# Second attention's value product in three products of rounded parts, the probabilities split by ScalarE and GpSimd

## The edit

The value product of the second attention becomes three float32r products into the same bank: rounded values and ones times rounded weights, remainders of the values times rounded weights (64 rows of output), and rounded values and ones times the remainders of the weights. ScalarE copies the masked `PT` to a rounded `Ph` one step later, and GpSimd subtracts `Ph` from `PT` into `Pl`. The lift in `stage_recur` stores the values as two parts: one more product with `minus` and one more ScalarE copy and store for each of the 17 tiles. GpSimd's splitting of the next head's queries is cut into 12 parts, one for each unit from the 13th of a head on. To fit into memory `PT` has 3 buffers where it had 4, the gates and outputs 2 where they had 4 and 2, the unsplit bias one where it had two, the output projection's weights are held ahead in 2 row groups and 6 late ones where it was 4 and 4, and the recurrence uses a tile `tail` of its own for part of its room.

```diff
     jobs = ([("bias", n) for n in range(2 * H)] + [("turn_uk", 0)] + [("squares", n) for n in range(len(PIECES))]
-            + [None] * 6 + [(part, n) for n in range(len(KEYS)) for part in ("high", "low")]
-            + [("values", t) for t in range(NE)])
-    spots = [(step, h, spot) for step, h in seq if step not in ("prepare", "keys", "queries") for spot in range(2)][8:]
+            + [None] * 2 + [(part, n) for n in range(len(KEYS)) for part in ("high", "low")]
...
                     sp.dma_start(KTs[z][j * P:(j + 1) * P, at:at + wd], src).then_inc(s_kst[n % 2], 16)
-                elif what == "values":
+                elif what in ("values", "values_low"):
                     rows, at = latent(n)
-                    sp.dma_start(VE[at, :], lifted_out[0:rows, n % 2, :]).then_inc(s_vst[n % 2], 16)
+                    z = what == "values_low"
+                    src = lifted_low[0:rows, n % 2] if z else lifted_high[0:rows, n % 2].bitcast(F32)
...
                         act.activation(scale[:], scale[:], ACT.Exp, scale=-0.5).then_inc(s_root, 1)
-                elif what == "values":
+                elif what in ("values", "values_low"):
                     rows = latent(n)[0]
                     if n >= 2:
-                        act.wait_ge(s_vst[n % 2], 16 * (n // 2))
-                    act.activation(lifted_out[0:rows, n % 2], pL[0:rows], ACT.Copy).then_inc(s_lx, 1)
+                        act.wait_ge(s_vst[n % 2], 32 * (n // 2))
+                    else:
+                        act.wait_ge(s_kst[n], 32 * ((len(KEYS) + 1 - n) // 2))
+                    to = lifted_low[0:rows, n % 2].bitcast(F32R) if what == "values_low" else lifted_high[0:rows, n % 2]
...
                                      skip_group_check=True)
+                elif what == "values_low":
+                    rows = latent(n)[0]
+                    last = pe.matmul(pL[0:rows], lhsT=minus[0:rows, 0:rows], rhs=lifted_high[0:rows, n % 2], start=False,
...
@@ -1865,8 +1874,9 @@
     sw = Sweep(heads, meta)
     NH, NK, U, NBL = len(heads), meta + S, len(sw.units), len(sw.blocks)
     NKT = -(-NK // P)
-    PVLAG, TAIL, SR, PR = (2, 10, 3, 3) if rel is None else (3, 11, 3, 4)
-    HALF, GATES, OUTS = QB4 // 2, 4, 4 if rel is None else 2
+    PVLAG, TAIL, SR, PR = (2, 10, 3, 3) if rel is None else (3, 11, 3, 3)
+    HALF, GATES, OUTS = (QB4 // 2, 4, 4) if rel is None else (QB4 // 2, 2, 2)
+    HR, LR, LATER = 3, 2, 13
     local_no = {h: n for n, h in enumerate(h for h in range(NH) if heads[h].local)}
     plain_no = {h: sum(1 for g in range(h) if g % NB == h % NB and not heads[g].local)
                 for h in range(NH) if not heads[h].local}
...
@@ -1880,7 +1890,11 @@
         ident_r = m.sb(n_("identr"), [P, P], F32R)
         QA, QL = ([m.sb(n_(f"{x}{b}"), [P, S], F32R) for b in range(NB)] for x in ("QA", "QL"))
         KA, KL = ([m.sb(n_(f"{x}{b}"), [P, NK], F32R) for b in range(NB)] for x in ("KA", "KL"))
-        vv = m.sb(n_("vv"), [P, NB, NKT, P])
+        if rel is None:
+            vv = m.sb(n_("vv"), [P, NB, NKT, P])
+        else:
+            vh, vl = m.sb(n_("vh"), [P, NB, NKT, P], F32R), m.sb(n_("vl"), [P, NB, NKT, HD], F32R)
+            Ph, Pl = (m.sb(n_(x), [P, r, QB4], F32R) for x, r in (("Ph", HR), ("Pl", LR)))
         PT = m.sb(n_("PT"), [P, PR, QB4])
         mxc = m.sb(n_("mxc"), [P, 2, 4, NJ + 1])
         Mx = m.sb(n_("Mx"), [P, 4 if rel is None else 1, P], F32R)
...
@@ -2213,21 +2237,31 @@
                 own_.settle()
                 gp.sem_inc(s_part, 1)
 
-            def split_queries(h):
-                b = h % NB
-                gp.wait_ge(s_rq, 32 * h)
-                if h >= NB:
-                    gp.wait_ge(s_sc, sw.head_unit0[h - NB + 1])
-                for at in PIECES:
+            def split_queries(h, part):
+                b, at = h % NB, PIECES[part % 4]
+                if part == 0:
+                    gp.wait_ge(s_rq, 32 * h)
+                    if h >= NB:
+                        gp.wait_ge(s_sc, sw.head_unit0[h - NB + 1])
+                if part < 4:
                     own_.up(gp.tensor_copy(QA[b][lower, at], rq[lower, at]))
-                own_.settle()
-                gp.sem_inc(s_part, 1)
-                for at in PIECES:
+                elif part < 8:
                     own_.up(gp.tensor_copy(QL[b][upper, at], rq[upper, at]))
-                for at in PIECES:
+                else:
                     own_.up(gp.tensor_tensor(QL[b][lower, at], rq[lower, at], QA[b][lower, at].bitcast(F32), ALU.subtract))
                 own_.settle()
-                gp.sem_inc(s_part, 1)
+                if part in (3, 11):
+                    gp.sem_inc(s_part, 1)
+
+            def rest(u):
+
+                h, j, kt = sw.units[u]
+                (c0, c1), nk = sw.columns(h, j, kt), sw.keys(j, kt)
+                gp.wait_ge(s_ph, u + 1)
+                if u >= LR:
+                    gp.wait_ge(s_pv, u - LR + 1)
+                gp.tensor_tensor(Pl[0:nk, u % LR, c0:c1], PT[0:nk, u % PR, c0:c1], Ph[0:nk, u % HR, c0:c1].bitcast(F32),
+                                 ALU.subtract).then_inc(s_pl, 1)
 
             locals_ = sorted(local_no)
             if rel is None:
...
                 load_raw(locals_[0])
-            for h in range(NH if rel is not None else 0):
-                split_bias(h)
-                if h >= 1:
-                    split_queries(h)
-                if h == 0:
-                    ones_beside_values(0)
-                    for b in range(1, NB):
-                        blank(b)
-                        ones_beside_values(b)
+            if rel is not None:
+                split_bias(0)
+                gp.wait_ge(s_bias, 2)
+                ones_beside_values(0)
+                for b in range(1, NB):
+                    blank(b)
+                    ones_beside_values(b)
+                for u in range(U):
+                    h = sw.units[u][0]
+                    ago = u - sw.head_unit0[h]
+                    rest(u)
+                    if h + 1 < NH and (ago == 0 or LATER <= ago < LATER + 12):
+                        gp.wait_ge(s_pl, u + 1)
+                    if h + 1 < NH and ago == 0:
+                        split_bias(h + 1)
+                        gp.wait_ge(s_bias, 2 * h + 4)
+                    if h + 1 < NH and LATER <= ago < LATER + 12:
+                        split_queries(h + 1, ago - LATER)
...
@@ -2350,12 +2393,23 @@
                     if j == 0:
                         if h < NB:
                             pe.wait_ge(s_ones[b], 1)
-                        pe.wait_ge(s_v[b], (32 if meta else 16) * (h // NB + 1))
+                        pe.wait_ge(s_v[b], (64 if meta else 16) * (h // NB + 1))
                 if heads[h].local and u == sw.unit0[B]:
                     n = sink_no[B]
                     pe.wait_ge(s_es, n + 1)
                     pe.matmul(pO[:, B % 2], lhsT=only[:], rhs=es[:, n % 2], start=True, stop=True)
-                pe.wait_ge(s_ex if rel is None else s_masked, u + 1)
+                if rel is not None:
+                    sums = pO[:, B % 2, c0:c1]
+                    both = vh[0:nk, b, kt, :]
+                    pe.wait_ge(s_ph, u + 1)
+                    pe.matmul(sums, lhsT=both, rhs=Ph[0:nk, u % HR, c0:c1], start=kt == 0, stop=True, skip_group_check=True)
+                    pe.matmul(sums[lower], lhsT=vl[0:nk, b, kt, :], rhs=Ph[0:nk, u % HR, c0:c1], start=False, stop=True,
+                              skip_group_check=True)
+                    pe.wait_ge(s_pl, u + 1)
+                    pe.matmul(sums, lhsT=both, rhs=Pl[0:nk, u % LR, c0:c1], start=False, stop=True, skip_group_check=True
+                              ).then_inc(s_pv, 1)
+                    return
+                pe.wait_ge(s_ex, u + 1)
                 pe.matmul(pO[:, B % 2, c0:c1], lhsT=vv[0:nk, b, kt, :], rhs=PT[0:nk, u % PR, c0:c1],
                           start=(kt == 0 and not heads[h].local), stop=(heads[h].local or u + 1 == sw.unit0[B + 1]),
                           skip_group_check=heads[h].local).then_inc(s_pv, 1)
...
@@ -2380,9 +2434,17 @@
                 (c0, c1), nk = sw.columns(h, j, kt), sw.keys(j, kt)
                 act.wait_ge(s_sc, u + 1)
                 if u >= PR:
-                    act.wait_ge(s_pv, u - PR + 1)
+                    act.wait_ge(s_pv if rel is None else s_pl, u - PR + 1)
                 act.activation(PT[0:nk, u % PR, c0:c1], pS[0:nk, u % SR, c0:c1], ACT.Exp, scale=0.125
                                ).then_inc(s_ex, 1)
+
+            def rounded(u):
+                h, j, kt = sw.units[u]
+                (c0, c1), nk = sw.columns(h, j, kt), sw.keys(j, kt)
+                act.wait_ge(s_masked, u + 1)
+                if u >= HR:
+                    act.wait_ge(s_pv, u - HR + 1)
+                act.activation(Ph[0:nk, u % HR, c0:c1], PT[0:nk, u % PR, c0:c1], ACT.Copy).then_inc(s_ph, 1)
 
             def max_rows(B):
```

(88 more changed lines are left out.)

## The program it belongs to

```python
def dsa_attention(q, c, qi, ki, wi, rel_bias, w_uk, w_uv):
    ...
        lg_s = jnp.einsum('bqhc,bqkc->bqhk', ql, c_sel).astype(jnp.float32) * scale
        ...
        lg_s = jnp.where(valid[:, :, None, :], lg_s, -jnp.inf)
        ...
        p = jax.nn.softmax(jnp.concatenate([lg_m, lg_s], axis=-1), axis=-1).astype(c.dtype)
        return (jnp.einsum('bqhm,bmc->bqhc', p[..., :N_META], c_m)
                + jnp.einsum('bqhk,bqkc->bqhc', p[..., N_META:], c_sel))
    ...
    return jnp.einsum('bthc,hcd->bthd', o_lat, w_uv).reshape(B, E, ATTN_WIDTH)
```

## The kernel as it stood

| | us |
|---|---|
| median of 3 runs | 3472.76 |
| lowest, highest | 3470.45, 3485.96 |
| the profiled execution, own time | 3470.25 |
| its span in the trace | 3468.6 |
| PE (TensorE) busy | 3195.8 |
| DVE (VectorE) busy | 2196.3 |
| ACT (ScalarE) busy | 1422.0 |
| POOL (GpSimd) busy | 918.4 |
| second attention, from about | 2700 to 3262 |
| value product `n_pO`, 704 instructions | 306.1 |
| exponential `n_PT`, 352 instructions | 177.3 |
| masking `n_PT`, 352 instructions | 222.2 |

### Its profile

How to read it: one execution, slowest core, us unless ns; L and a number is a source line. 1 busy time by engine, 2 the same in 40 slices (tenths; PEclk the granted TensorE clock), 3 DMA queues, 4 the chain that set the end, 5 groups by cost and what they waited for, 6 DMA issues and landing times. The chain is left out here.

```text
span 3468.6 us, 43493 instructions
## 1 busy us (share of the span) xinstructions
PE 3195.8 (92%) x15136; PEld 2443.3 (70%) x15136; DVE 2196.3 (63%) x4300; ACT 1422.0 (41%) x2479; POOL 918.4 (26%) x833
## 2 busy tenths in 40 slices
PE   4999999899999999988789999997897899999898
PEld 4799888666666667866568877886775566666577
DVE  7111111267777776332489998995774799999766
ACT  5000001044444444212258998342555344444454
POOL 0111111158646453000421323334222111211000
PEclk9999999999999999999899999998998899999999
DMA  5321223485565533445311345364133623322354
GB/s 212 105 82 59 85 91 115 118 170 130 127 143 120 119 86 127 149 135 207 80 40 53 95 126 166 110 171 159 73 119 114 177 63 82 83 63 57 125 155 131
DMA packets 331917, 400.80 MB, mean 116 GB/s; under 512 B 100324, under 2 KB 249188, under 8 KB 319124
## 3 DMA queue, kind: packets, MB, share of 16 engines
q1 hardware_dynamic: 261080, 303.96, 30.6%
q10 hardware_dynamic: 66784, 73.17, 7.0%
q0 software_dynamic: 3840, 20.98, 2.6%
HBM read 265.39 MB, written 132.62 MB: 115 GB/s over the span
## 5 line engine op out<-in xcount | busy, mean ns | idle before, releaser
L2359 PE MATMUL f_pO<-f_PT,f_vv 128*128 128x512 f32 (+3 forms) x944 | 375.3, 479 | 0.0
L2384 ACT ACTIVATE f_PT<-f_pS 128x512 f32<-128x512 f32 (+3 forms) x472 | 222.9, 472 | 334.1 <-PE f_pS L2327 154.0
L3038 DVE TENSOR_SCALAR_CACHE_REDUCE sharedI<-xI,TI 128x768 bf16<-128x768 f32 (+10 forms) x276 | 339.6, 1297 | 5.8 <-DVE TI L3044 5.5
L2842 PE MATMUL cbank<-hT_high,cw_hi 128*128 128x512 f32 x800 | 318.7, 398 | 19.8 <-DVE cw_lo L2997 7.1
L585 PE MATMUL p_bank<-hT_high,p_w_hi 128*128 128x512 f32 (+1 forms) x768 | 304.6, 397 | 15.8 <-DVE p_w_lo L708 15.8
L2842 PE MATMUL cbank<-hT_low,cw_hi 128*128 128x512 f32 x800 | 315.9, 395 | 0.0
L2842 PE MATMUL cbank<-hT_high,cw_lo 128*128 128x512 f32 x800 | 315.6, 394 | 0.0
L2384 ACT ACTIVATE n_PT<-n_pS 128x512 f32<-128x512 f32 (+4 forms) x352 | 177.3, 504 | 333.6 <-PE n_pS L2339 179.7
L2359 PE MATMUL n_pO<-n_PT,n_vv 128*128 128x512 f32 (+4 forms) x704 | 306.1, 516 | 0.0
L585 PE MATMUL p_bank<-hT_low,p_w_hi 128*128 128x512 f32 (+1 forms) x768 | 303.4, 395 | 0.0
L585 PE MATMUL p_bank<-hT_high,p_w_lo 128*128 128x512 f32 (+1 forms) x768 | 302.5, 394 | 0.0
(11 more groups left out here) (454 smaller groups left out, 7649.9 us busy)
## 6 DMA issues: line engine op xcount, KB each, us to landing
f_zz<-scratch_z ACTq DMA_DIRECT2D x128, 128.0 KB, 3.2
c_w_first<-in_w_in_dram SPq DMA_DIRECT2D x26, 512.0 KB, 4.3
cw_raw<-in_w_in_dram SPq DMA_DIRECT2D x25, 512.0 KB, 4.4
p_w_raw<-in_w_in_dram SPq DMA_DIRECT2D x22, 512.0 KB, 3.8
lent<-scratch_qkb POOLq DMA_DIRECT2D x40, 256.0 KB, 10.2
scratch_z<-p_stage ACTq DMA_DIRECT2D x32, 256.0 KB, 2.4
scratch_qk_high<-p_stage ACTq DMA_DIRECT2D x32, 256.0 KB, 2.5
scratch_qk_low<-p_stage_low ACTq DMA_DIRECT2D x32, 256.0 KB, 3.2
```

The lines of the kernel that those rows point to most:

```text
L2359: pe.matmul(pO[:, B % 2, c0:c1], lhsT=vv[0:nk, b, kt, :], rhs=PT[0:nk, u % PR, c0:c1], start=(kt == 0 and not heads[h].local), stop=(heads ...
L2384: act.activation(PT[0:nk, u % PR, c0:c1], pS[0:nk, u % SR, c0:c1], ACT.Exp, scale=0.125).then_inc(s_ex, 1)
L2842: last = pe.matmul(bank[:, p % RING, 0:wd], lhsT=w_part[pw][b][:, c, :], rhs=rhs, start=(c == 0 and a == 0), stop=(c == DC - 1 and a == 2))
L3038: own_.up(v.tensor_scalar(junk_v[:, own_.at % 2, 0:(i + 1) * P], scores(i), T[:, j:j + 1], None, compare, ALU.add, accum_out=count[:, j:j ...
```

## Measured

The kernel now needs 5.2% more time.

The changed kernel takes 3654.9 us (median, 3651.5 to 3669.6), the kernel before 3480.7 us beside it: ratio 1.052, 95% interval 1.050 to 1.054, or 174 us slower. From the first exponential to the last, the second attention took 553 us and now takes 727 us, so nearly all of it lies there. The two traces are of executions of 3,470 and 3,655 us, 185 us apart: 173 in the attention, and 12 because it starts later. The output stage behind it is as long as before.

What follows compares the result with a forecast made beforehand. VectorE was to bound the second attention, GpSimd just behind: 70 becomes 89 to 90 us per head, about +150 us over 8 heads, plus perhaps 5 for chain, stores and loads; predicted 3,628 us, range 3,545 to 3,715.

Steps and rivals of the forecast that it cites:

- VectorE becomes the bound: Second attention: masking slowed by GpSimd's subtractions takes VectorE from 64 to 90 us per head, GpSimd just behind at about 76.
- The price of the longer chain: Exponential, mask, rounding, subtraction over three buffers, with the split values' stores and loads, adds perhaps 5 us.
- the two engines slow each other: GpSimd and VectorE both working from SBUF: 512-column masking 0.69 us alone, 1.53 under a subtraction; masking about 25 becomes 50 per head.
- TensorE's saving: Value product: three rounded products take 0.69 us against about 0.86 for the float32 pair, saving 5 to 6 us per head.
- The other side: Subtraction and masking fall into each other's gaps, TensorE's saving shows up to VectorE's 64.4 us per head; about 3,430 us; faster 0.06.

## Review

### Why the range held, and which step of the prediction failed

The measured 3,655 us lie inside the forecast 3,545 to 3,715 us, 27 us above the likeliest 3,628, and the direction was right. The mechanism was half of what was forecast, and that the number came so near is in part luck: VectorE was sized 15 us per head too high, and waits that had been priced at almost nothing filled the gap.

**Main cause.** GpSimd's subtraction of each unit. With it cut to 16 columns, and every wait, the rounding and the three products kept, the kernel took 3,507 us for 3,655: its width is worth about 147 of the 174 us. It costs in two ways. The value product, the next exponential and so TensorE, ScalarE and VectorE wait in turn for it, and masking and subtraction hold each other up besides. With the changed kernel's subtractions replaced by ones of the same shapes that nobody waited for, it took 3,557 us; with such subtractions added to the kernel before, that one took 3,536 us for 3,475. So the wait is worth at most 98 us and the load at least 61. In both of these runs the subtraction read a single tile and was shorter, 1.18 us on average at 512 columns for 1.52, so the exact shares are open; with masking's missing 22 us put back the wait is worth about 76 us, which is an estimate. The rest lies in the fewer buffers (about 10 us by themselves), the lift, the rounding and the hand-overs.

**"VectorE becomes the bound": this step failed.** It said that a head goes from 70 to 89 or 90 us because VectorE fills it, with GpSimd at 76. A head takes 91.6 us, but VectorE is busy only 75 of 90 us and GpSimd 65, and VectorE's masking waits 113 us in all for exponentials. Masking was sized at 25 us a head before, where the trace has 28 (222 us over 8 heads), and at 50 after, where it measured 40 (323 us): a rise of 12 and not of 25. VectorE is nearly full only where nobody waits for the subtraction, 577 of 626 us, and that run took 3,557 us.

**The price of the longer chain was mis-sized.** The prediction gave the chain exponential, mask, rounding, subtraction over three buffers, with the lift's stores and loads, 5 us in all. Waiting for the subtraction alone cost some 76 (the estimate) to 98. What was missed is the number of places that wait: the exponential for a free buffer, and TensorE in its own order, where the third product of one unit stands ahead of later scores. Giving the weights a fourth buffer left the time at 3,652 us, since ScalarE's 174 us of waiting for the subtraction turned into 200 us of waiting for scores, and TensorE kept waiting for the subtraction.

**That the two engines slow each other was right; how, the rows say more exactly.** The prediction took masking to be slower by a factor whenever GpSimd is busy. The trace shows turns: of the 108 maskings of 512 columns that began while a subtraction ran, 107 ended 0.55 us after that subtraction's end, whatever was left of it, and the 154 wide subtractions that began during a masking ended 1.12 to 1.18 us after it. A masking that began first took its usual 0.63 to 0.70 us. The Trainium skill, SBUF — State Buffer, section Who interferes with whom, states that a VectorE instruction with two SBUF inputs contends with a GpSimd instruction that reads SBUF, and that one with at most one SBUF input, outside VectorE's 2-port modes, does not. The trace agrees: the row maximum with its scores in PSUM stayed at 0.68 us beside the same subtractions. GpSimd was taken to be busy 85% of the time; it was 70% (509 of 726 us), since it waits as well.

**GpSimd's order holds a transfer on the path, which the prediction did not see.** The split of the next head's queries comes between subtractions, and in six heads GpSimd stood for about 5 us on the transfer of the raw queries, with every engine behind it. Begun four units later, the wait was gone, a head took about 89 us for 91.6, and the kernel 3,647 us; TensorE then stood 41 us in all for the queries of the next head, which were now split too late.

**TensorE's saving did not show.** It was put at 5 to 6 us a head and expected to be hidden. TensorE's busy time in the attention went from 535 to 591 us. Its mean granted clock in that stretch was 0.91, and 1.00 (2.4 GHz) before; the engine now stands idle between units, where before it was busy 96% of the time. With the subtraction cut to 16 columns it was busy 513 us at 0.96, so the lighter product is to be seen there, 22 us in all. How the 591 us divide between the clock and products that no longer overlap was not measured.

**The other side**, 3,430 us if masking and subtraction hardly collide, did not come: with subtractions added to the kernel before, that nobody waited for, masking already took 288 us for 222.

### To carry to other kernels

Before moving an element-wise step to an idle engine, count who will wait for it and in what order those engines work, and not only whether the engine has room: here a step of 1.3 to 1.8 us per unit on an engine that was 19% busy held the three others. Where each engine's work is in order, one more buffer at one place may only move the wait to the next place that needs the same result, as it did here. When the engines that were fullest both lose busy share (TensorE from 96 to 81%, VectorE from 90 to 83%) and none is full, look for a ring of waits before naming a new bound. And when a stand-in takes the place of an instruction, compare its own duration first: here one of the same shape with both inputs in one tile took 1.04 us for 1.26.

### What the runs showed of the hardware

VectorE's masking and GpSimd's subtraction, both with two inputs in SBUF, do not run beside each other: the one that begins second ends a fixed time after the first, 0.55 us for a masking of 512 columns that takes 0.68 alone, and 1.12 to 1.18 us for a subtraction that takes 1.26 alone. The same 0.55 us stands in the kernel before, behind the subtractions that split the queries, in all 17 cases.

A subtraction of 512 columns took 1.26 us from two tiles and 1.04 in place on one tile. The two differ in inputs, output and values, and which of these counts was not tried.

A subtraction of 16 columns took GpSimd 0.21 us at the least, one of 512 columns 1.26, so the narrow one cost a sixth for a thirty-second of the columns.

Kernels with the same code up to the attention started it up to 8 or 9 us apart: 2,717, 2,721 and 2,726 us with the changed lift, 2,706, 2,707 and 2,715 us with the old one. The 12 us by which the attention starts later in the changed kernel can so be given to the lift's further products and stores only as about 10 us, with that much doubt; it wasn't measured by itself.
